# Expert weights cast to bf16 ahead of a mixture of experts: 28 chunks in place of 20, in shorter rows, issued over more stages

### What does this kernel compute?

```python
h = layer_norm(x, emb_ln_g, emb_ln_b)
proj = h @ w_in                                  # 1024 -> 1696
attn_out = mla_attention(...)                    # 8 heads, q and kv latents, rotary key
conv_out = conformer_conv(...)                   # GLU, depthwise conv 31, LayerNorm, silu
h = layer_norm(ALPHA * h + concat(attn_out, conv_out) @ w_o, ln1_g, ln1_b)
# mixture of experts: 16 experts, each takes its top 256 tokens
affinity = softmax(h @ w_router)
gates, idx = top_k(affinity.T, 256)
xg = h[idx]                                      # 16 x 256 x 1024
y = (silu(xg @ w_gate) * (xg @ w_up)) @ w_down   # hidden width 2048
moe = scatter_add(y * gates, idx)
out = layer_norm(ALPHA * h + moe, ln2_g, ln2_b)
```

### What was edited?

The list of chunks that are cast ahead goes from 20 (five in every 16) to 28 (every second one from chunk 9 on). Each cast transfer is read as halves of its rows: the 256 pieces of gate and up have 8 KB of bf16 in place of 16, those of down 4 KB in place of 8, and the first halves of all 128 rows come first. The casts are issued as 3 chunks in s0 (behind tile 11), 5 in s1, 6 in s2, 10 in s3 and 4 in s5, where it was 5 in s1, 6 in s2 and 9 in s3. The early load of precast chunks in s6 goes, since none of the first five chunks is in the list now.

```diff
-PRE = [c for c in range(E * NCH) if c % 16 in (2, 5, 8, 11, 14)]
+PRE = [c for c in range(9, E * NCH, 2)]
...
+    def rows(ap, j):
+        return ap.rearrange("p (j f) -> j p f", j=j)
+
     def cast_chunks(e, lo, hi):
         for i in range(lo, hi):
-            e.dma_start(out=wgu_s[i], in_=wgu_d[PRE[i]]).then_inc(precast, 16)
-            e.dma_start(out=wd_s[i], in_=wd_d[PRE[i]]).then_inc(precast, 16)
+            e.dma_start(out=rows(wgu_s[i], 2), in_=rows(wgu_d[PRE[i]], 2)).then_inc(precast, 16)
+            e.dma_start(out=rows(wd_s[i], 2), in_=rows(wd_d[PRE[i]], 2)).then_inc(precast, 16)
...
             e.tensor_tensor(out=xt[:], in0=xt[:], in1=g0a[:], op=ALU.mult).then_inc(pool_g, 1)
+            if t == 11:
+                cast_chunks(e, 0, 3)
...
     def pool_s1(e):
         gate(e, end_s0)
-        cast_chunks(e, 0, 5)
+        cast_chunks(e, 3, 8)
...
     def pool_s2(e):
         gate(e, end_s1)
-        cast_chunks(e, 5, 11)
+        cast_chunks(e, 8, 14)
...
     def pool_s3(e):
...
-        cast_chunks(e, 11, len(PRE))
+        cast_chunks(e, 14, 24)
...
                 e.tensor_tensor(out=r_[:], in0=r_[:], in1=b1[:], op=ALU.add).then_inc(pool_r, 1)
+                if t % 3 == 0 and t < 12:
+                    cast_chunks(e, 24 + t // 3, 25 + t // 3)
...
     def sp_s6(e):
         gate(e, end_s5)
         e.wait_ge(precast, 32 * len(PRE))
-        for c in range(NWB):
-            if c in PRE:
-                load_precast(e, c)
```

### Where does the old version spend its time?

How to read it: one execution, slowest core, us unless ns; L and a number is a source line. 1 busy time by engine, 2 the same in 40 slices (tenths; PEclk the granted TensorE clock), 3 DMA queues, 4 the chain that set the end, 5 groups by cost and what they waited for, 6 DMA issues and landing times.

```text
span 2332.3 us, 34053 instructions; the slowest of 8 cores (2308.1 to 2332.3 us)
## 1 busy us (share of the span) xinstructions
PE 1739.4 (75%) x12748; PEld 1099.0 (47%) x12748; DVE 628.3 (27%) x1565; ACT 770.9 (33%) x1180; POOL 333.0 (14%) x270
## 2 busy tenths in 40 slices
PE   0179968777777776995399998789878889679840
PEld 0134423222333332454277776667656667457630
DVE  4930113433101115544411111111111111111128
ACT  0531333446877783442022221112111112111114
POOL 0420120001000003663001110001000000000015
PEclk9999988999989997765599999999989999889975
DMA  8269709984999913315949999999999999999946
GB/s 190 90 73 109 90 0 109 116 101 63 110 110 112 110 24 128 109 64 127 171 106 202 212 185 201 205 195 196 193 200 189 200 196 192 193 197 196 199 107 233
DMA packets 45951, 338.41 MB, mean 145 GB/s; under 512 B 7648, under 2 KB 9056, under 8 KB 27488
## 3 DMA queue, kind: packets, MB, share of 16 engines
q0 software_dynamic: 22960, 223.68, 65.5%
q1 hardware_dynamic: 22832, 112.56, 14.5%
HBM read 509.04 MB, written 96.47 MB: 260 GB/s over the span
## 4 chain that ended last, share of the span: by engine, by line
PE 61%; DVE 12%; ACT 10%; issue 8%; another core or an unknown queue 4%; DMA 2%; POOL 1%; DVEq 0%; SPq 0%; ACTq 0%; POOLq 0%
PE ps L1238 10%; PE ps L1240 10%; PE ps L1219 10%; PE ps L1255 9%; ACT ptb L755 6%; PE ps L440 4%; PE ps L728 3%; PE ps L740 2%; PE ps L565 1%; PE ps L427 1%; PE ps L912 1%; PE ps L429 1%; DMA invf<-c_invf 1%; DVE qT L700 1%
## 5 line engine op out<-in xcount | busy, mean ns | idle before, releaser
L1238 PE MATMUL ps<-xgT,wgu 128*128 128x256 bf16 x2048 | 277.4, 280 | 112.8 <-DMA wgu<-w_gu 95.2
L1323 DVE TENSOR_TENSOR actT<-ps,sa 128x256 bf16<-128x256 f32 x256 | 108.7, 425 | 875.7 <-ACT sa L1283 864.5
L1283 ACT ACTIVATE sa<-ps 128x256 f32<-128x256 f32 x256 | 98.1, 383 | 683.5 <-PE ps L1240 683.4
L1238 PEld LDWEIGHTS ps<-xgT,wgu 128*128 128x128 bf16 x2048 | 203.2, 100 | 194.3 <-issue 127.4
L1255 PE MATMUL ps<-wdb,actT 128*128 128x512 bf16 x1024 | 266.3, 386 | 14.1 <-DMA wdb<-w_down 14.1
L1240 PE MATMUL ps<-xgT,wgu 128*128 128x256 bf16 x2048 | 275.8, 279 | 0.0
L755 ACT ACTIVATE ptb<-ps 128x1024 bf16<-128x1024 f32 x256 | 253.7, 1022 | 56.2 <-PE ps L728 52.2
L1219 PE MATMUL ps<-Pm,h1b 128*128 128x256 bf16 x2048 | 228.4, 274 | 0.0
L1240 PEld LDWEIGHTS ps<-xgT,wgu 128*128 128x128 bf16 x2048 | 205.6, 100 | 28.5
L1219 PEld LDWEIGHTS ps<-Pm,h1b 128*128 128x128 bf16 x2048 | 201.4, 98 | 27.4
L740 PEld LDWEIGHTS ps<-vaug,ptb 128*128 128x128 bf16 x2048 | 86.6, 101 | 200.3 <-issue 198.2
(11 more groups left out here) (215 smaller groups left out, 1876.1 us busy)
## 6 DMA issues: line engine op xcount, KB each, us to landing
wgu<-w_gu POOLq DMA_DIRECT2D x44, 2048.0 KB, 61.0
wdb<-w_down POOLq DMA_DIRECT2D x44, 1024.0 KB, 68.7
w_gu_bf<-w_gu POOLq DMA_DIRECT2D x20, 2048.0 KB, 106.1
wgu<-w_gu_bf SPq DMA_DIRECT2D x20, 2048.0 KB, 21.1
w_down_bf<-w_down POOLq DMA_DIRECT2D x20, 1024.0 KB, 115.4
wdb<-w_down_bf SPq DMA_DIRECT2D x20, 1024.0 KB, 32.9
xt<-x SPq DMA_DIRECT2D x32, 512.0 KB, 4.0
moe_acc<-r SPq DMA_DIRECT2D x16, 512.0 KB, 2.8
```

Source lines behind the costliest of these rows:

```text
L1238: e.matmul(gb[:, 0:CAP], lhsT=wgu[s][:, 0, k, j * 128:(j + 1) * 128], rhs=xgT[:, k, :], start=(k == 0), stop=(k == 7))
L1283: e.activation(out=sa[ft % 2][:], in_=bank(4 + ft % 2)[:, 0:CAP], func=AF.Silu).then_inc(act_sa, 1)
L1323: e.tensor_tensor(out=actT[n % 4][:], in0=bank(4 + ft % 2)[:, CAP:2 * CAP], in1=sa[ft % 2][:], op=ALU.mult).then_inc(dve_at, 1)
```

### How long did it take before?

| what | value |
|---|---|
| median of 3 runs | 2334.13 us |
| the profiled execution: time, span of the slowest core | 2333.39 us, 2332.3 us |
| spans of the 8 cores | 2308.1 to 2332.3 us |
| TensorE, ScalarE, VectorE, GpSimd busy | 75%, 33%, 27%, 14% |
| DMA moved | 338.41 MB, 145 GB/s on the mean |
| TensorE waiting for gate and up weights, for down weights | 95.2 us, 14.1 us |
| casts to DRAM: issued | 136.0 to 564.2 us |
| gate and up chunk from fp32, issue to landing, median | 61.0 us |
| gate and up chunk from the scratch, issue to landing, median | 21.1 us |

### What happened to the run time?

Change in run time: +11.7%.

The changed kernel takes 2621.19 us (median of 4 runs, 2596.51 to 2622.77) against 2335.85 us before: a ratio of 1.1167, 95% interval 1.1077 to 1.1257. It is 12% slower.

What follows compares the result with a forecast made beforehand. The experts, from 1160 us on, were taken as bound by full DMA engines loading weights, not by TensorE. From 2334 us, less 91 for swapped loads, plus 12 for slower transfers and issuing, plus 5 for near-matching: 2260 us, range 2220 to 2292.

Steps and rivals of the forecast that it cites:

- 5 us because the ring of chunk buffers and TensorE would be nearly matched: Experts: 5 us added to the time, as weight loading and TensorE's own work would take nearly equally long.
- 28 casts at 28 us each: Ahead of the experts: casts begun near 105 us need 800 us, fitting before 1080 us in partly idle DMA time.
- 12 us for slower loads and stores and for GpSimd's issuing: Ahead of the experts: 12 us added for slower transfers and for GpSimd's issuing in first LayerNorm and router stage.
- Nine swaps of a load from fp32 for one from the scratch: Experts: nine direct loads become scratch loads, 10 us saved each, 91 us; DMA per expert 62 us, above TensorE's 58.67.
- The way to a slower kernel: Casts in shorter rows take 45 us, end near 1365 us; experts start 190 us late, about 2380 us; chance 0.04.
- the whole 143 us: Experts: end near 2242 us against 2099 us for TensorE alone; weight waits 109.3 us, the rest lower clock; only 91 counted.

### Why was the prediction wrong?

The forecast was 2260 us; the kernel takes 2621. The sum had a gain in the experts (91 us) and a small price ahead of them (12 us, and 5 us because the ring of chunk buffers and TensorE would be nearly matched).

**The main cause is the shape of the cast transfers.** A row cut in two was written as a transfer whose outermost dimension is 2. By the packet counts such a transfer has its data on 2 of the 16 DMA engines, 128 pieces on each, and 128 packets of 4 bytes on each of the other 14: 56 transfers x 14 x 128 = 100352 tiny packets, which are gone when the rows are cut in 16, and a cast alone kept 0.13 of the engines' time busy. GpSimd gets seven such transfers out and stands at the eighth until the seven have landed: 655 us of standing in all, and what it should do next (a memset that the convolution waits for, the multiplications by the LayerNorm gain in the router stage) stands with it. With each half written as a transfer of its own, 128 rows outermost, and everything else as in the change, the kernel took 2274.6 us: 347 us of the 2621 go by that alone. With only the split put into the kernel before, it took 131 us more.

**The step that failed: 28 casts at 28 us each, which fit ahead of 1080 us in DMA time that is partly idle.** The 28 us were read from casts with whole rows and carried over to another shape. What a cast took was not even the worst of it: seven at a time they landed 11.53 MB in 129 us, 35 us for a chunk. But the sum counted only time of the DMA engines, and a transfer that GpSimd can't issue is paid by GpSimd. The last cast was issued at 1348 us.

**"12 us for slower loads and stores and for GpSimd's issuing."** Measured: 332 us to the start of the experts. 180 of them fall ahead of the convolution (TensorE waited 174 us for the memset), 57 in attention and up to the output projection, and 92 in the router stage. In the latter two the late casts hold up others as well: TensorE waited 99.7 us for the router's constants in place of 15.0, x tiles took 18.1 us from issue to landing in place of 4.0, and a lone cast on its two engines stopped GpSimd for 82 us more. With the rows cut in 16, so that all engines had data but each still got 128 pieces of a transfer, the kernel took 2445.9 us: GpSimd stopped at the eighth cast just the same (convolution 151 us late), while the two late stages lost 13 us together in place of 177 and a lone cast stopped GpSimd for 18 us (attention's scores are set aside here: 26 us longer than before the change with rows cut in 16, 28 us shorter in the changed kernel). So the stop at every eighth transfer explains most of the early loss, and the two engines, which make a stop longer, most of the late one. The second half of this rests on one run, in which the pieces were shorter too.

**Nine swaps of a load from fp32 for one from the scratch save 91 us, as an expert's loads stay above TensorE's 58.67 us.** Right in its mechanism, a little large: the experts took 1081.1 us before and 1010.8 after, 70 us less, with the DMA engines still full (0.95 to 0.98 of the time). TensorE's waits for weights fell from 109.3 to 49.8 us. A like gain came in every kernel with 28 chunks (1000.8 to 1014.3 us), whatever the shape of the casts, and not with 20 (1072.9).

**The way to a slower kernel** that the forecast named was seen in part: that the work behind the casts on GpSimd's queue would wait. It was laid on short rows that run slowly, and given 4%; its 2380 us, with the experts 190 us late, also comes out only if the experts save the whole 143 us that they took beyond TensorE's own work. Short rows were not slow: as transfers of their own, pieces of 4 and 8 KB gave the fastest kernel of all, 2274.6 us, inside the forecast's range (2220 to 2292). That its experts began 11 us later than before the change, close to the 12 us allowed, is luck: the other stages ahead of them took 39 us more, 30 of these in the router stage, and attention's scores 27 us less, at a higher clock that no term of the forecast had.

The Trainium skill states the rule behind the two engines: "DMA: Bandwidth & Descriptors", the section on why a DMA increments its semaphore by 16, says that the number of engines is the largest up to 16 that divides the slowest dimension of both sides, and that for GpSimd's transfers with fewer than 16 the engines are consecutive ones from a cursor that goes round. The trace agrees as far as it goes: a lone cast kept 0.13 of the engines' time busy at 27 GB/s, and seven in flight together ran at 90 GB/s, so they were not all on the same two; which engines they were on stands in no row. GpSimd's stops don't follow from this rule, as they came with all 16 engines at work as well.

The number of casts and their places were not free either: with whole rows, 28 chunks at the changed places, the kernel took 2342.7 us. The experts gained 67 us there, and the convolution and the router stage gave 72 back, the first while a load of 2 KB beside the long pieces took 102.8 us to land (28.6 us beside the halves as transfers of their own).

### What carries over to other kernels?

Before cutting a transfer's rows, look at what becomes its outermost dimension: keep 128 rows there and issue the parts as transfers of their own. When a DMA's shape changes, its price from the old shape doesn't carry over, and the first thing to read afterwards is the packet count by size and the idle time "issue" ahead of the issuing instructions on that engine. Work that others wait for (here the memset) belongs ahead of a long run of issues, not behind it; no run here tried that.

### What did the runs show of the hardware?

- GpSimd stopped at the eighth cast in the three kernels whose casts put 128 packets (and one for the semaphore) on each engine: 7 x 129 = 903 places went in, 8 x 129 = 1032 did not. With 128 rows outermost, 8 pieces on each engine, 32 transfers went out by 152.5 us without a stop, 32 x 9 = 288 places. That it is the places that are counted is worked out from these; the limit itself was not looked for. In the changed kernel a place did not come free when its own transfer landed: six of the seven casts ahead of the stop at 1171 us had landed by 1142 us, and GpSimd still stood at the eighth, for 82 us, until the seventh had landed.
- A transfer of whole, contiguous chunks from DRAM to DRAM was not sent row by row: in the DMA records the 20 casts before are 1920 packets of 32 KB of bf16 on q0, though a row is 16 KB (8 KB for down).
- Attention's scores took 280 to 282 us at a granted clock of 0.97 to 1.00 on all cores in the three kernels with rows in halves (the change, the split alone, each half a transfer of its own), 308 to 311 us at 0.90 to 0.93 before and with whole rows, and 334 us at 0.87 to 0.91 with rows in 16, although no line of it differs. Why the clock held there was not tried.
